# Evictions of a finished group ahead of the attention arithmetic on VectorE, in the fused projection stage of a two-block transformer

### What does this kernel compute?

```python
u = rmsnorm(h, mix_norm[i])
z = u @ w_in[i]                      # pool | q | k | v | forget logits
pool_out = pool_mixer(p, pool_w[i], pool_scale[i])
q = rmsnorm(q, q_norm[i])
k = rmsnorm(k, k_norm[i])
log_f = jax.nn.log_sigmoid(f_logit + b_forget[i])
att_out = fox_attention(q, k, v, log_f.transpose(0, 2, 1))
# fox_attention: s = q.k / sqrt(Dh) + cum_t - cum_s, causal, softmax, @ v
h = h + jnp.concatenate([pool_out, att_out], axis=-1) @ w_out[i]
```

### What does the change do?

Inside VectorE's loop over the steps, the evictions of the finished group (`mix_evict`, at m = 4, 8, ..., 32) are called ahead of `mix_dve(m)` and no longer behind it. Both stay behind the `w_lo` of step m. `mix_evict` and `mix_dve` themselves are unchanged, and so are the other engines.

```diff
@@ -2124,12 +2124,8 @@
                     if m == 3:
                         root_dve(dve, "mix_2")
                     if m % 4 == 0 and 0 < m <= 32:
-                        late = m // 4 - 1
-                    else:
-                        late = None
+                        mix_evict(dve, m // 4 - 1)
                     mix_dve(dve, m)
-                    if late is not None:
-                        mix_evict(dve, late)
                     if m in (40, 41):
                         out_add(dve, m - 40)
                     if m in (41, 42, 45):
```

### Where does the old version spend its time?

The page is one execution under the profiler, slowest core; times in us unless marked ns, Lnnn a source line. Parts: engine busy times, 40 slices in busy tenths (PEclk is TensorE's granted clock), DMA queues, the critical chain, the costliest instruction groups (busy, mean ns, idle before and its releaser), DMA issues.

```text
span 3303.4 us, 57521 instructions
## 1 busy us (share of the span) xinstructions
PE 3132.1 (95%) x25282; PEld 3072.8 (93%) x25282; DVE 1927.0 (58%) x1816; ACT 1210.0 (37%) x1058; POOL 201.6 (6%) x194
## 2 busy tenths in 40 slices
PE   3399978899999999999999999999999999999999
PEld 2399858799999999999999999999899999999999
DVE  7999768776444444745445544564556554555454
ACT  2254433333333333433333333343334333333333
POOL 3344130000000000000000000000030000000000
PEclk6699969899999999999999999999999999999999
DMA  9776608678555555555555555567635555555554
GB/s 336 250 260 241 237 31 289 217 259 283 179 183 190 183 186 190 181 176 170 175 178 171 173 178 178 169 190 135 124 127 179 182 188 186 184 190 180 189 183 136
DMA packets 328703, 630.47 MB, mean 191 GB/s; under 512 B 22453, under 2 KB 24009, under 8 KB 328281
## 3 DMA queue, kind: packets, MB, share of 16 engines
q1 hardware_dynamic: 317512, 624.79, 57.8%
q10 hardware_dynamic: 11040, 3.51, 0.5%
HBM read 626.16 MB, written 2.10 MB: 190 GB/s over the span
## 4 chain that ended last, share of the span: by engine, by line
PE 81%; DVE 3%; issue 1%; ACT 1%; DVEq 0%; ACTq 0%
PE ps L545 23%; PE ps L546 23%; PE ps L547 23%; PE ps L1861 2%; PE ps L1863 2%; PE ps L1862 2%; PE ps L1898 1%; PE ps L1899 1%; PE ps L1900 1%; DVE w_lo L412 1%; DVE accb L426 0%; ACT w_hi L407 0%; PE ps L1802 0%; PE ps L1776 0%; PE ps L1812 0%
## 5 line engine op out<-in xcount | busy, mean ns | idle before, releaser
L412 DVE TENSOR_TENSOR w_lo<-raw,w_hi 128x2048 fp32r<-128x2048 f32 x496 | 1141.0, 2301 | 1229.5 <-ACT w_hi L407 1229.3
L407 ACT ACTIVATE w_hi<-raw 128x2048 fp32r<-128x2048 f32 x496 | 949.8, 1915 | 1777.9 <-PE ps L547 1550.9
L545 PE MATMUL ps<-act_hi,w_hi 128*128 128x256 f32 (+1 forms) x4288 | 1221.9, 285 | 46.0 <-DVE w_lo L412 23.1
L546 PE MATMUL ps<-act_lo,w_hi 128*128 128x256 f32 (+1 forms) x4288 | 1219.0, 284 | 0.0
L547 PE MATMUL ps<-act_hi,w_lo 128*128 128x256 f32 (+1 forms) x4288 | 1217.3, 284 | 0.0
L545 PEld LDWEIGHTS ps<-act_hi,w_hi 128*128 128x128 f32 x4288 | 814.1, 190 | 49.4 <-issue 29.4
L545 PE MATMUL ps<-hid_hi,w_hi 128*128 128x256 f32 (+1 forms) x2880 | 814.4, 283 | 7.1 <-DVE w_lo L412 7.1
L546 PEld LDWEIGHTS ps<-act_lo,w_hi 128*128 128x128 f32 x4288 | 813.8, 190 | 0.0
L547 PEld LDWEIGHTS ps<-act_hi,w_lo 128*128 128x128 f32 x4288 | 813.4, 190 | 0.0
L547 PE MATMUL ps<-hid_hi,w_lo 128*128 128x256 f32 (+1 forms) x2880 | 812.4, 282 | 0.0
L546 PE MATMUL ps<-hid_lo,w_hi 128*128 128x256 f32 (+1 forms) x2816 | 794.5, 282 | 0.0
(11 more groups left out here) (328 smaller groups left out, 2050.1 us busy)
## 6 DMA issues: line engine op xcount, KB each, us to landing
raw<-in_w_ada SPq DMA_DIRECT2D x96, 1024.0 KB, 5.1
raw<-in_ffn_w_gate SPq DMA_DIRECT2D x88, 1024.0 KB, 5.0
raw<-in_ffn_w_up SPq DMA_DIRECT2D x88, 1024.0 KB, 5.0
raw<-in_ffn_w_down SPq DMA_DIRECT2D x88, 1024.0 KB, 5.1
raw<-in_w_in SPq DMA_DIRECT2D x64, 1024.0 KB, 6.3
raw<-in_w_ffn_gate SPq DMA_DIRECT2D x44, 1024.0 KB, 5.0
raw<-in_w_ffn_up SPq DMA_DIRECT2D x44, 1024.0 KB, 5.1
raw<-in_w_ffn_down SPq DMA_DIRECT2D x44, 1024.0 KB, 5.1
```

The costliest lines, as they stand in the source:

```text
L407: act.activation(w_hi[b][:, :, :], raw[j % RING][:, :, :], ACT.Copy).then_inc(hi_ready, 1)
L412: dve.tensor_tensor(w_lo[b][:, :, :], raw[j % RING][:, :, :], w_hi[b][:, :, :].bitcast(F32), ALU.subtract).then_inc(lo_ready, 1)
L545: pe.matmul(o, whi, hi[:, k, cols], start=(k == 0 and not (shared and m % 2)), stop=False)
L546: pe.matmul(o, whi, lo[:, k, cols], start=False, stop=False)
```

### How long did it take before?

| | before |
|---|---|
| median of 3 runs | 3305.19 us |
| profiled execution, its time | 3305.19 us |
| its span | 3303.4 us |
| PE busy | 3132.1 us (95%) |
| DVE busy | 1927.0 us (58%) |
| ACT busy | 1210.0 us (37%) |
| chain that ended last | PE 81%, DVE 3%, issue 1%, ACT 1% |
| granted TensorE clock, mean | 0.968 |

### What did the forecast say?

The prediction took TensorE as the limit: waits of 2 x 2.5 + 2 x 2.7 = 10.4 us, plus 0.15 us at each of four boundaries, make 11 us, hence 3316.2 us, range 3312.5 to 3319.5.

### What happened to the run time?

Change in run time: +0.61%.

The changed kernel takes 3325.37 us (median of 4 runs, 3324.17 to 3327.39) against 3304.96 us before on the same chip (3303.85 to 3306.71): slower by 20.4 us, ratio 1.0061 with a 95% interval of 1.0045 to 1.0077.

The account below looks back on a forecast made before the run.

Parts of the forecast that it names:

- TensorE sets the pace, so only waits of TensorE count: From 2190 to 2490 us TensorE is busy throughout; moving VectorE's work costs nothing unless TensorE comes to wait for it.
- The arithmetic is held up behind the fourth eviction, and TensorE meets it at its scores and transposes: At group boundaries the attention arithmetic starts later (2405.45 instead of 2400.84 us); TensorE stands 2.5 or 2.7 us each.
- Only steps 16, 20, 28 and 32 have it: At steps 4, 8, 12 and 24 no probabilities are pending; the other four boundaries sum to 10.4 us.
- Nothing is given back later: TensorE's slip stays lost behind the stage; otherwise the time stays near 3306 us (chance within 0.2%: 0.07).
- Nothing more is lost: ScalarE's exponential and next weight split slip by the same amount, without further loss, because TensorE stays the limit.
- 0.15 us at each wait for the restart: Estimated addition at each of the boundaries at steps 16, 20, 28 and 32, raising 10.4 us to 11 us.
- The clock of 1.00 that the prediction read for the stage: TensorE's granted clock in the slice shown from 2190 to 2490 us, read from the profile before the change.

### Why the prediction named the right cause and half of the loss

The kernel became slower by 20.4 us (3304.96 to 3325.37 us) where 11 us were forecast (3316.2 us, range 3312.5 to 3319.5). The stage runs in steps, one for each chunk of weights; every fourth step closes a group of four output tiles, which VectorE then copies, scaled, out of PSUM (the evictions). The main cause: with the evictions first, VectorE waits for the last product of a group before it does the attention arithmetic that TensorE needs right behind that product. TensorE stands idle at four boundaries between groups, about 10 us in all, and around each stand its granted clock is halved for some microseconds, which costs about another 10 us. With extra products put into TensorE's waits and nothing else changed, the clock stayed at 1.00 and the kernel took 3317.66 us, 9.9 us above the kernel before.

- **TensorE sets the pace, so only waits of TensorE count: right.** Before, it was busy in all 300 us of the stage at clock 1.00. With two of the four evictions ahead it was so again, and the time did not change (ratio 1.0001, 0.9991 to 1.0010), though VectorE's order did.
- **The arithmetic is held up behind the fourth eviction, and TensorE meets it at its scores and transposes: right, and a little too dear.** In the changed kernel, at step 28, it starts at 2413.51 us, right behind the fourth eviction of 2413.15 us, and the trace puts 5.8 us down to the logits (the scaled scores) and 3.9 us to the normalised probabilities, four times each. That makes 9.7 us; the forecast had 10.4 us for the same waits, 2.5 and 2.7 us at a boundary, where 2.3 to 2.6 us were measured.
- **Only steps 16, 20, 28 and 32 have it: right.** With the new order at the other four steps only, the kernel took the time of before (ratio 0.9999, 0.9990 to 1.0009), and the traced stretch from step 16 to the end of the stage was 256.5 us in both.
- **Nothing is given back later: right.** The stage became 21.2 us longer in the traces, and the whole 20.4 us by the medians.
- **"Nothing more is lost", with 0.15 us at each wait for the restart: wrong, and this is the step that failed.** The restart was mis-sized: 0.6 us were put down for all four boundaries, and the halved clock alone costs about 10 us. Behind the wait at step 16 the granted clock is 0.50 to 0.55 from 2306 to 2312 us, and TensorE does 9 to 11 matmuls in 2 us instead of 15 to 18. From step 16 to the end of the stage the changed kernel takes 277.7 us, the one with the waits filled 267.6 us, and the one before 256.5 us. So the held-up order costs 11.1 us and the clock 10.1 us over four boundaries: on average 2.5 us at each, beside a wait of 2.4 us.

That the held-up order alone costs 11.1 us, just what the whole sum forecast, is in part luck. No run shows a restart of 0.15 us. The recorded idle time of 9.7 us was below the forecast, and 1.4 us came on top of it where the sum had 0.6. An estimate of those 1.4 us: a product's record is 0.29 us long while products follow one another at 0.126 us, so a wait costs about 0.16 us more than the idle time behind the record, and eight waits make 1.3 us.

The trace of before gave a warning, though not a certain one. There TensorE waited 3.20 us for weights in the first block, which its timeline shows as:

```profile
603.56 0.39 PE L545 MATMUL ps<-act_hi,w_hi 128*128 128x256 f32 x1 [3.20 <-DVE w_lo L412]
```

The slices of 2 us around that wait (columns: PE busy, matmuls, granted clock, DMA share, GB/s):

```profile
600.00:602.00 2.00, 0.36 (x3) 1.00 0.10 6
602.00:604.00 2.00, 0.44 (x3) 1.00 0.49 28
604.00:606.00 2.00, 2.00 (x14) 0.64 0.50 187
606.00:608.00 2.00, 2.00 (x11) 0.51 0.81 310
608.00:610.00 2.00, 2.00 (x19) 1.00 1.03 375
```

The clock lost is 2 x 0.36 + 2 x 0.49 = 1.7 us. Four such dips would have raised the sum from 11 to about 18 us; the dips here were longer (by slices of 1 us, 3.4 us of clock lost at each of three steps and 1.7 us at step 20; a part of that fell into time in which TensorE stood anyway). But the same trace has three shorter waits, of 1.36 us each (they end at 696, 743 and 790 us), behind which the clock stays at 1.00. The first of them:

```profile
695.99 0.38 PE L545 MATMUL ps<-act_hi,w_hi 128*128 128x256 f32 x1 [1.36 <-DVE w_lo L412]
694.00:696.00 2.00, 0.64 (x7) 1.00 0.56 122
696.00:698.00 2.00, 2.00 (x17) 1.00 1.05 407
```

The forecast stand of 2.5 us lies between the two, so a halved clock behind it was a rival to be priced, at about 1.7 us a boundary, and could not be ruled out. The clock of 1.00 that the prediction read for the stage was the clock of a TensorE that never waited, and it was carried over to one that does.

The Trainium skill ("TensorE: Matmul & The Clock Gate", section "HAM oscillation — how this bites in real kernels") describes this pattern for waits on DMA between bursts of matmuls: the wait lowers the clock, and the next burst starts slow. The pattern is the same in this case's trace, with VectorE as what is waited for: 0.50 at each of the four boundaries. The lengths differ: the waits of the page's example last about 3 to 5 us, and the longest here is 1.55 us, with a second one of about 1 us behind a score.

### What carries over to other kernels?

In a queue that is served in order, an instruction that waits for the newest result of another engine should not stand ahead of one that this engine needs next; what counts is not how much work is moved, but whether the held-up result crosses the moment it is asked for (two evictions ahead: nothing; three: 6.4 us; four: 20.4 us). When a change makes a full TensorE wait, price the wait and the slow stretch behind it; here the second doubled the loss. Take its price from the places in the trace of before where TensorE stood, the long waits and the short ones: where some lowered the clock and some did not, it belongs in the range and among the rivals. The 40 slices of the profile's page are too coarse for that: ask for slices of 1 or 2 us around the wait.

### What did the runs show of the hardware beyond expectation?

- Two short waits with a score between them (1.35 and 0.95 us at steps 16 and 28, 1.55 and 0.95 us at step 20, 1.55 and 1.01 us at step 32) were enough to halve the granted clock at all four boundaries, for 3.4 to 6.8 us each.
- With three evictions ahead and the fourth behind, a single wait of 0.95 us at each of the four boundaries lowered the clock twice (steps 28 and 32) and left it at 1.00 twice (16 and 20). Steps 16 and 28 have the same pieces of attention around the wait. So the length of the wait alone does not decide. The first block shows the same: at one of its waits for weights TensorE stood idle for 2.5 us in the kernel with the waits of the stage filled (between 644 and 648 us), and the clock stayed at 1.00, while at the same wait in the kernel with two evictions ahead it stood 2.16 us (until 649.01 us), and the clock fell to 0.50. What decides was not settled.
- With three evictions ahead only one execution was profiled, so how often the clock falls there is open. The spread of its times (3311.23 to 3319.38 us in 10 runs) does not tell: the kernel with two evictions ahead, whose traced stage has no dip, spreads almost as widely (3304.48 to 3312.23 us in 10 runs).
- The small pieces alone (score, transposes, weighted sum), done without a wait in the kernel before, left the clock at 1.00 in every slice of 1 us from 2190 to 2500 us.
